# Loading the odd mixer's weights inside layer 0's block, and the last sum and norm inside layer 1's block

## The diff under test

The input weights of the odd mixer and the transposed norm vectors are loaded by SyncE in layer 0's block, behind the loop's last expert weights, once pair 14's up products are done; they have semaphores of their own, and the three w1/w3 slots change places, so that the two that the weights lie in are the ones free by then. The pairs loaded early in each mixer are therefore 1 and 2, and pair 0 comes later. The last sum and norm becomes a further part of layer 1's block: TensorE puts in the residual before the experts' rows land, the sample is summed on VectorE, ScalarE applies mean and deviation, VectorE the gain, GpSimd the bias of three tiles, and the last tile is finished and stored in halves.

```diff
-        W.load13(sp, 0)
         W.load13(sp, 1)
+        W.load13(sp, 2)
...
-                W.load13(sp, 2)
+                W.load13(sp, 0)
...
+class OddAhead:
+    def load(self, sp):
+        sp.dma_start(self.fgT, D["ln_ffn_g"][0].rearrange("(k p) -> p k", p=P), allow_slow_non_contiguous=True).then_inc(self.lnT_in, 16)
+        sp.dma_start(self.fbT, D["ln_ffn_b"][0].rearrange("(k p) -> p k", p=P), allow_slow_non_contiguous=True).then_inc(self.lnT_in, 16)
+        for c in range(3):
+            sp.dma_start(self.w[c], win[:, :, self.first[c]:self.first[c] + self.width[c]]).then_inc(self.w_in[c], 16)
...
...

+                sp.wait_ge(h_ps, PEELED)
+                after(sp)
...
+                pool.sem_inc(E.scattered, 1)
...
+def last_sum(nc, S, W):
+    def sync(sp):
+        sp.wait_ge(E.h_ps, PEELED)
+        sp.dma_start(g, S.d["ln_ffn_g"][1:2, :].to_broadcast([P, DM])).then_inc(ln_in, 16)
+        sp.dma_start(b, S.d["ln_ffn_b"][1:2, :].to_broadcast([P, DM])).then_inc(ln_in, 16)
+        sp.wait_ge(E.scattered, 1)
+        for t in (0, SAMPLE, 1, 2, 3):
+            sp.dma_start(y[0:ROWS[t], t, :, :], S.y_pairs[t * P:t * P + ROWS[t], :, :]).then_inc(y_in[t], 16)
...
+    def tensor(pe):
+        pe.wait_ge(E.x_scaled, NT)
+        product(0, ident, x_tok[:, 0, :], True, False)
+        pe.wait_ge(E.y_sb, E.pe_end * 2)
...
+        for t in FULL:
+            pe.wait_ge(d_weight, t + 1)
+            pe.wait_ge(y_in[t], 16)
+            product(t, weight[:, 2 * t, :], y[:, t, 0, :], False, False)
+            product(t, weight[:, 2 * t + 1, :], y[:, t, 1, :], False, True).then_inc(p_sum, 1)
+    def scalar(act):
...
+        for t in FULL:
+            act.wait_ge(d_var, t + 2)
+            alink(root(t, P))
+            alink(A.activation(shift[:, t:t + 1], minus[:, t:t + 1], ACT.Identity, scale=rstd[:, t:t + 1]))
+            for h in range(2):
+                A.activation(z[:, t, h * HALF:(h + 1) * HALF], bank[BANKS[t][h]][:], ACT.Identity,
+                             bias=shift[:, t:t + 1], scale=rstd[:, t:t + 1]).then_inc(a_norm, 1)
+    def vector(dve):
...
+        link(V.scalar_tensor_tensor(s, y[0:n, SAMPLE, 0, :], gates[0:n, SAMPLE, 0:1], x_tok[0:n, SAMPLE, :], ALU.mult, ALU.add))
+        link(V.scalar_tensor_tensor(s, y[0:n, SAMPLE, 1, :], gates[0:n, SAMPLE, 1:2], s, ALU.mult, ALU.add))
+        statistics(SAMPLE, [s[:, h * HALF:(h + 1) * HALF] for h in range(2)])
...
+        summed(0)
+        for t in range(1, NT - 1):
+            summed(t)
+            dve.wait_ge(a_norm, 2 * t)
+            V.tensor_tensor(z[:, t - 1, :], z[:, t - 1, :], g, ALU.mult).then_inc(d_gain, 1)
+        for h in range(2):
+            half = z[:, 3, h * HALF:(h + 1) * HALF]
+            dve.wait_ge(a_norm, 7 + h)
+            link(V.tensor_tensor(half, half, g[:, h * HALF:(h + 1) * HALF], ALU.mult))
+            V.tensor_tensor(half, half, b[:, h * HALF:(h + 1) * HALF], ALU.add).then_inc(d_out, 1)
+    def gpsimd(pool):
...
+            nc.gpsimd.tensor_tensor(z[:, t, :], z[:, t, :], b, ALU.add).then_inc(g_out, 1)
...
         S.slot13 = [weights(f"first{j}", [P, 2, W13 // 2]) for j in range(SLOT13)]
+        S.slot13 = [S.slot13[2], S.slot13[0], S.slot13[1]]
...
-            layer_block(nc, W, odd_mixer(nc, S, W), *moe(nc, S, W))
-        combine_last(nc, S, 1)
+            layer_block(nc, odd_mixer(nc, S, W), *moe(nc, S, W, nothing_ahead), last_sum(nc, S, W))
```

More of the change, by code:

```diff
@@ L850, in even_mixer, with __init__ @@
     return Part(sync, scalar, vector, gpsimd, tensor)
+class OddAhead:
+    def __init__(self, nc, ctx, S):
+        self.S, self.width, self.first = S, [AW, MW, MW], [0, AW, AW + MW]
+        front = Span(nc, "m1_", MAP["first"], MAP["first"] + 2 * W13)
+        self.w = [front(f"w{c}", [P, KT, n]) for c, n in enumerate(self.width)]
+        self.xT = front("xT", [P, KT, TOK])
+        self.fgT, self.fbT = front("ffn_gT", [P, KT]), front("ffn_bT", [P, KT])
+        self.w_in = [ctx.enter_context(nc.semaphore(f"odd_w_in{c}")) for c in range(3)]
+        self.lnT_in = ctx.enter_context(nc.semaphore("odd_lnT_in"))
+    def load(self, sp):
+        D = self.S.d
+        sp.dma_start(self.fgT, D["ln_ffn_g"][0].rearrange("(k p) -> p k", p=P), allow_slow_non_contiguous=True).then_inc(self.lnT_in, 16)
+        sp.dma_start(self.fbT, D["ln_ffn_b"][0].rearrange("(k p) -> p k", p=P), allow_slow_non_contiguous=True).then_inc(self.lnT_in, 16)
+        win = D["w_in_odd"][0].rearrange("(k p) n -> p k n", p=P)
+        for c in range(3):
+            sp.dma_start(self.w[c], win[:, :, self.first[c]:self.first[c] + self.width[c]]).then_inc(self.w_in[c], 16)
 def odd_mixer(nc, S, W):
@@ L856, in odd_mixer @@
     KEYS = SEQ + PAST + DEC
-    FIRST, FW = [0, AW, AW + MW], [AW, MW, MW]
+    FW = S.odd.width
     KPOS = [0, 128, 256, 384, SEQ + PAST]
     if True:
-        front, late, back = (Span(nc, "m1_", MAP["first"] + i * W13, MAP["first"] + (i + 2) * W13) for i in (0, 2, 4))
+        late, back = (Span(nc, "m1_", MAP["first"] + i * W13, MAP["first"] + (i + 2) * W13) for i in (2, 4))
         sb = late
@@ L869, in odd_mixer @@
         with Stage(nc, "m1w_") as wc, ExitStack() as inner:
-            w = [front(f"w{c}", [P, KT, FW[c]]) for c in range(3)]
-            xT = front("xT", [P, KT, TOK])
-            w_in = [wc.sem(f"w_in{c}") for c in range(3)]
+            w, w_in, fgT, fbT, lnT_w = S.odd.w, S.odd.w_in, S.odd.fgT, S.odd.fbT, S.odd.lnT_in
+            xT = S.odd.xT
             pc = inner.enter_context(Stage(nc, "m1p_"))
             pb, sem = back, pc.sem
-            ws = front("ws", [P, 4, P])
+            ws = pb("ws", [P, 4, P])
             gv = late("gv", [P, 2, MW])
@@ L881, in odd_mixer @@
             fg, fb = pb("ffn_g", [P, DM]), pb("ffn_b", [P, DM])
-            fgT, fbT = pb("ffn_gT", [P, KT]), pb("ffn_bT", [P, KT])
             fst, fmv, frs, fhalf, ftmp = pb("fst", [P, 12]), pb("fmv", [P, 2]), pb("frs", [P, 1]), pb("fhalf", [P, 1]), pb("ftmp", [P, 1])
             y_in = [sem("y_in0"), sem("y_in1")]
-            ln_w, lnT_w = sem("ln_w"), sem("lnT_w")
+            ln_w = sem("ln_w")
             d_sum, d_z, p_z, a_z, g_gain, g_tok = (sem(x) for x in ("d_sum", "d_z", "p_z", "a_z", "g_gain", "g_tok"))
@@ L924, in _ @@
             def _(sp):
-                win = D["w_in_odd"][0].rearrange("(k p) n -> p k n", p=P)
                 def load_y(t):
@@ L931, in load_y @@
                     sp.dma_start(yin[t % 2][0:n, :, :], S.y_pairs[t * P:t * P + n, :, :]).then_inc(y_in[t % 2], 16)
-                def load_w(c):
-                    sp.dma_start(w[c], win[:, :, FIRST[c]:FIRST[c] + FW[c]]).then_inc(w_in[c], 16)
                 load_y(0)
-                load_w(0)
                 load_y(1)
-                load_w(1)
-                load_w(2)
                 sp.dma_start(fg[:], D["ln_ffn_g"][0:1, :].to_broadcast([P, DM])).then_inc(ln_w, 16)
@@ L961, in alink @@
                     act.wait_ge(ach.sem, ach.inc(ins))
-                act.dma_start(fgT[:], D["ln_ffn_g"][0].rearrange("(k p) -> p k", p=P), allow_slow_non_contiguous=True).then_inc(lnT_w, 16)
-                act.dma_start(fbT[:], D["ln_ffn_b"][0].rearrange("(k p) -> p k", p=P), allow_slow_non_contiguous=True).then_inc(lnT_w, 16)
                 def turned_z(t):
@@ L1572, in odd_mixer, with moe @@
             return Part(sync, scalar, vector, gpsimd, tensor)
-def moe(nc, S, W):
+def moe(nc, S, W, after):
     bank, x_tok, ident, gates = S.bank, S.x_tok, S.ident("ident"), S.gates
@@ L1818, in moe @@
             going, g_cp, s_cp = es("going"), es("g_cp"), es("s_cp")
+            E = W.experts = State()
+            E.h_ps, E.y_sb, E.xT_sb, E.x_scaled, E.scattered = h_ps, y_sb, xT_sb, es("x_scaled"), es("scattered")
             def sync(sp):
@@ L1933, in tensor @@
                     down_products(b)
-                end = pe.value_load(meta[0:1, MAXB:MAXB + 1], min_val=PAIRS, max_val=NPAIR)
+                end = E.pe_end = pe.value_load(meta[0:1, MAXB:MAXB + 1], min_val=PAIRS, max_val=NPAIR)
                 with pe.Fori(PEELED, end, 1) as b:
@@ L1968, in scalar @@
                     if b < NT:
-                        A.activation(x_tok[0:ROWS[b], b, :], x_tok[0:ROWS[b], b, :], ACT.Copy, scale=ALPHA)
+                        A.activation(x_tok[0:ROWS[b], b, :], x_tok[0:ROWS[b], b, :], ACT.Copy, scale=ALPHA).then_inc(E.x_scaled, 1)
                 end = act.value_load(meta[0:1, MAXB:MAXB + 1], min_val=PAIRS, max_val=NPAIR)
@@ L2005, in moe @@
             return routing, Part(sync, scalar, vector, gpsimd, tensor)
[L2008 to L2114, removed]
@@ L2117, in layer_block, with product, alink, root @@
-def layer_block(nc, W, mixer, routing, experts):
+def last_sum(nc, S, W):
+    bank, x_tok, ident, gates, E = S.bank, S.x_tok, S.ident("ident"), S.gates, W.experts
+    sem = W.named("c_")
+    FULL, SAMPLE = range(NT - 1), NT - 1
+    BANKS = [(6, 7), (2, 3), (4, 5), (0, 1)]
```

(128 more changed lines are left out.)

## The computation

```python
# layer 0:  x = LN(ALPHA*x + even_mixer(x));  x = LN(ALPHA*x + hier_moe(x), ln_ffn[0])
# layer 1:  x = LN(ALPHA*x + odd_mixer(x));   y = LN(ALPHA*x + hier_moe(x), ln_ffn[1])
def odd_mixer(h, ...):
    cq, ckv, kpe, u, v = split_cols(h @ w_in, (256, 128, 32, 512, 512))     # w_in_odd: 1024 x 1440
    ...
def hier_moe(h, ...):   # each token: 2 of 32 experts, each (silu(x @ w1) * (x @ w3)) @ w2, weighted by its gates
    ...
def layernorm(x, g, b): # over the 1024 of a row
    return (x - mean) * rsqrt(var + 1e-5) * g + b
```

## Baseline

| | |
|---|---|
| median of 3 runs | 1171.64 us (1169.56 to 1176.83) |
| profiled execution: its own time, its span | 1169.13 us, 1167.3 us |
| mean granted TensorE clock | 0.937 |
| TensorE busy | 1016.5 us (87%) |
| VectorE, ScalarE, GpSimd busy | 388.2, 218.2, 120.8 us |
| moved by DMA | 276.70 MB, mean 237 GB/s |
| TensorE's wait for w1/w3 in both expert stages | 51.6 us |
| last scatter of layer 0 issued; first projection of the odd mixer | 522.81; 547.46 |
| last scatter of layer 1 issued; last store issued | 1125.14; 1163.86 |

### Profiler output for the unedited kernel

The page is one execution under the profiler, slowest core; times in us unless marked ns, Lnnn a source line. Parts: engine busy times, 40 slices in busy tenths (PEclk is TensorE's granted clock), DMA queues, the critical chain, the costliest instruction groups (busy, mean ns, idle before and its releaser), DMA issues. The chain is left out here.

```text
span 1167.3 us, 11907 instructions
## 1 busy us (share of the span) xinstructions
PE 1016.5 (87%) x4504; PEld 513.1 (44%) x4504; DVE 388.2 (33%) x1141; ACT 218.2 (19%) x523; POOL 120.8 (10%) x102
## 2 busy tenths in 40 slices
PE   6999999998999778887999779899889997787777
PEld 3355555457344223336455445554654432232322
DVE  0022225656112111114466454564731211111117
ACT  3022211120211001110333532221102111100100
POOL 0000000001111111112233220000011111011100
PEclk9999999997999989997999979998879999898988
DMA  9700007068899999949400029000849999999644
GB/s 326 274 1 1 1 7 293 1 222 333 319 419 419 419 420 421 419 173 321 161 4 3 4 95 374 27 19 19 331 159 403 420 419 420 422 420 414 246 164 170
DMA packets 66455, 276.70 MB, mean 237 GB/s; under 512 B 18930, under 2 KB 22995, under 8 KB 39968
## 3 DMA queue, kind: packets, MB, share of 16 engines
q1 hardware_dynamic: 50528, 252.99, 53.9%
q0 software_dynamic: 9856, 17.91, 4.1%
q10 hardware_dynamic: 6016, 5.06, 1.5%
HBM read 269.02 MB, written 24.72 MB: 252 GB/s over the span
## 5 line engine op out<-in xcount | busy, mean ns | idle before, releaser
L1894 PE MATMUL bank<-first,l_e_xT 128*64 128x512 f32 x1056 | 249.8, 628 | 51.6 <-DMA first<-in_expert_w 51.6
L1894 PEld LDWEIGHTS bank<-first,l_e_xT 128*64 128x64 f32 x1056 | 84.0, 145 | 213.0 <-issue 154.8
L1907 PE MATMUL bank<-second,l_e_hidT 128*64 128x512 f32 x528 | 122.2, 603 | 7.6 <-issue 7.1
L713 PE MATMUL bank<-m_w,m_xT 128*128 128x512 f32 x256 | 115.0, 605 | 1.5 <-ACT m_xp L523 1.5
L1980 DVE TENSOR_TENSOR l_e_hid<-l_e_sil,bank 128x256 f32<-128x256 f32 x33 | 13.9, 421 | 289.4 <-ACT l_e_sil L1957 289.4
L1209 PE MATMUL bank<-m_w,m_xT 128*128 128x512 f32 (+1 forms) x192 | 81.9, 582 | 7.8 <-ACT m_xT L971 7.8
L1957 ACT ACTIVATE l_e_sil<-bank 128x256 f32<-128x256 f32 x33 | 12.7, 383 | 376.7 <-PE bank L1894 376.7
L1989 DVE COPY l_e_y<-bank 128x512 f32<-128x512 f32 x66 | 45.6, 691 | 104.1 <-PE bank L1907 104.1
L713 PEld LDWEIGHTS bank<-m_w,m_xT 128*128 128x128 f32 x256 | 48.5, 194 | 59.5 <-issue 57.6
L1907 PEld LDWEIGHTS bank<-second,l_e_hidT 128*64 128x64 f32 x528 | 42.0, 138 | 65.1 <-issue 65.1
L1410 PE MATMUL bank<-m1a_wo,m1a_catP 128*128 128x512 f32 x128 | 60.5, 616 | 0.0
(11 more groups left out here) (338 smaller groups left out, 1103.9 us busy)
## 6 DMA issues: line engine op xcount, KB each, us to landing
first<-in_expert_w SPq DMA_DIRECT2D x132, 1024.0 KB, 23.7
second<-in_expert_w SPq DMA_DIRECT2D x66, 1024.0 KB, 24.7
m_w<-in_w_in_even SPq DMA_DIRECT2D x4, 2048.0 KB, 21.8
m_wo<-in_w_out_even SPq DMA_DIRECT2D x1, 4096.0 KB, 27.9
x_rows<-x_tok SPq DMA_DIRECT2D x8, 512.0 KB, 3.5
m_w<-in_w_in_odd SPq DMA_DIRECT2D x2, 2048.0 KB, 21.4
m1a_wo<-in_w_out_odd SPq DMA_DIRECT2D x1, 4096.0 KB, 13.0
c_y<-y_rows SPq DMA_DIRECT2D x4, 1024.0 KB, 10.4
```

Source lines behind the costliest of these rows:

```text
L713: mm = T.matmul(bank[c % 2][0:n, :], xT[:, k, t * P:t * P + n], w[c][:, k, :], start=(k == 0), stop=(k == KT - 1))
L1894: mm = T.matmul(UP_PS[SLOTS * c:SLOTS * (c + 1), :], xT[:, k, SLOTS * c:SLOTS * (c + 1)], W.w13(pair, c)[:, :, k, :], start=(k == 0), stop ...
L1907: mm = T.matmul(Y_PS[h][SLOTS * c:SLOTS * (c + 1), :], hidT[:, f, SLOTS * c:SLOTS * (c + 1)], W.w2(pair, c)[:, f, h * HALF:(h + 1) * HALF] ...
```

## A guess before measuring

The prediction took VectorE to bound the new last stage; 3.5 us gained at the seam and 8 at the end sum to 11.5, from 1171 to about 1159.5 us, range 1154 to 1166.

## Measured

The edit saved 1.2% of the run time.

The changed kernel took 1158.08 us (median of 4 runs, 1156.13 to 1166.00), the kernel before beside it 1174.24 us; the ratio is 0.988, interval 0.984 to 0.992. The execution that was profiled took 1156.27 us with a span of 1154.5 us, 12.8 us under the span of before. Timed again, beside another set of runs of before, the same kernel took 1164.91 us (median of 8), ratio 0.991 (0.988 to 0.994). So some 11 to 14 us are gone.

What follows compares the result with a forecast made beforehand.

Steps and rivals of the forecast that it cites:

- The two places: Seam from layer 0 to the odd mixer, 3.5 us gained, and the program's end, 8 us gained.
- The gain at the seam: Layer 0 to the odd mixer: late vector 3.7 us, y sooner 2, less 2 for the gather, net 3.5 us.
- a vector that came late: Odd mixer's start: ScalarE can't write xT until the second transposed norm vector lands, 3.7 us on the path.
- y rows that come sooner: Odd mixer's start: first tile of y no longer shares the queues with the weights, estimated gain 2 us.
- a held gather: Layer 0's last pair: early loads run beside its gather, could cost up to 6 us, charged 2.
- The gain at the end: Last sum and norm: 29.8 us before, 22.5 after, start 1.4 earlier, larger last store 0.5 back; gain 8 us.
- GpSimd's adds: Last stage: GpSimd adds three biases while VectorE bounds the stage; no time charged for them on VectorE's path.
- VectorE's start: Last stage: the start comes about 1.4 us earlier, without block end and barrier.
- the forecast's own count of passes: Last stage on VectorE: five statistics (10 us) and nine full passes (11.4) make 21.4 us, with hand-overs 22.5.
- The feared other side: Before the seam: gather and scatter held 6 us each, clock falls, GpSimd lags; about 1172 us, no separate chance given.

## Review

### Why the prediction was right, and where its sum was off

The kernel became 1.2% faster (ratio 0.988, again 0.991), at 1158 us where 1159.5 was forecast. The two places were right, and so was the total, but not the sizes: 3.5 us were forecast at the seam between layer 0 and the odd mixer and 8 in the last stage, 11.5 in all; the profiled pair shows 3.1 and 4.4, 7.5 in all, and 5.3 us elsewhere. That the total came so near is in part luck.

**Main cause.** Two stretches became shorter, and that is shown. The rebuilt last stage: from the issue of the last scatter to the end 42.2 us became 37.8. In four traces with it (the changed kernel twice, the new stage without the early loads, and with only the vectors loaded early) the stretch is 37.6 to 38.2 us, in three with the old stage 42.2 to 45.1. The seam, from the up products of layer 0's last pair to the end of the odd mixer's first projection: 47.2 us became 44.2 in the profiled pair, and over all traces 45.9 to 47.2 became 44.2 to 44.9. In times it shows less sharply. The new stage without the early loads took 0.995 of before (0.992 to 0.998), the early loads without the new stage 1.000 (0.997 to 1.003); but both also have the new order of the weight slots, which alone took 0.996 (0.994 to 0.999). Timed side by side, from that order alone to the whole change the median falls from 1169.90 to 1164.91 us, 5.0 us, and the two stretches of their traces shorten by 1.0 and 4.2.

**The gain at the seam was forecast at 3.5 us: 3.7 for a vector that came late, 2 for y rows that come sooner, less 2 for a held gather.** The net was close in the profiled pair (3.1; against the two other traces with the old seam, 45.9 us each, it is 1 to 2), and the terms cancel differently. The late vector was right: ScalarE, which writes the first tile turned for the projection, no longer waits for it and starts 1.1 us after TensorE began to turn the tile in place of 4.9. A term was missing: in the shorter gap TensorE keeps its clock, and the first projection takes 5.85 us, not 8.35, 2.5 us less (before, the granted clock was 0.50 in its first 4.9 us, behind 4.48 us without work); it takes 5.85 or 5.86 us in all five traces with early vectors and 7.28 or more in the three without. The y rows hardly came sooner: VectorE's first wait for them is 4.02 us after, 4.33 before. And the held gather was mis-sized: TensorE waited 2.3 us for it, and ran the 16 down products behind the wait in 5.29 us in place of 3.65, at a granted clock of 0.52 for its first 3.5 us; with the rest of the hand-over the last pair, start of its up products to its scatter, takes 17.8 us in place of 14.2. That is 3.5 us, not 2. With only the two 4 KB vectors loaded early and the weights left where they were, the gather landed in 2.2 us again, the last pair took 14.2 and the seam 40.8 us, and TensorE never waited for a weight. So 8 KB did the work at the seam, and the early weights, the visible part of the change here, cost 3.4 us of it. They aren't quite for nothing: left where they were, they delayed the mixer's constants and small weights (up to 19.0 us to land in place of 9.0), and TensorE waited 1.4 us for these later. Why a small gather suffers beside large loads: the Trainium skill, DMA: Bandwidth & Descriptors, Queues, rings and completion order, says that each DMA engine goes round the queues that have work and drains a whole packet before it changes. The direction agrees with the traces (2.2 us alone, 6.1 beside the mixer's weights, about 8 beside the experts' weights); that it is this mechanism no run here isolates.

**The gain at the end was forecast at 8 us; the stretch gave 4.4.** The steps that failed are GpSimd's adds, put at nothing on VectorE's path, and VectorE's start. VectorE bounds the stage, as forecast, but takes 24.0 us (1126.21 to 1150.21), not 22.5. Its first half-add of the last tile took 2.71 us in place of 0.69, because GpSimd's 2.72 us add of tile 2's bias ran over it. With that one GpSimd add left out the half-add took 0.69 us and the end 35.4 us in place of 37.8, so this is shown. VectorE's gains of tiles 1 and 2 took 1.77 and 1.69 us where that of tile 0 took 1.23, and each began while a GpSimd add ran; that these 1.0 us have the same cause is argued, since no run leaves those adds out. Without all three VectorE would need some 21 us (24.0 less 2.0 and 1.0), so the forecast's own count of passes was not too short. The Trainium skill states the rule in SBUF — State Buffer, SBUF: two separate sides: VectorE and GpSimd share a pair of ports by "an exclusive lock, not a bandwidth split", taken also by a VectorE operation with two SBUF inputs against a GpSimd operation that reads SBUF, and the one that starts later is blocked for the whole instruction. The trace agrees: VectorE's long half-add ends at 1148.87, 0.54 us after GpSimd's add ended at 1148.33. The start was also later than forecast: it was to come 1.4 us sooner than the old stage's first product, 7.5 us after the last scatter; VectorE waits for the sample's rows, the second of the stage's five loads, and begins 9.5 us after the scatter (1116.74 to 1126.21). The longer work (1.5 us) and the later start (2.0) make up nearly all of the miss of 3.6.

**Why the total still came out.** 7.5 of the 12.8 us in the profiled pair lie in the two stretches. The largest of the others is the even mixer with layer 0's routing, where the same products run and the first up product comes 4.3 us sooner; 3.9 of these are gone ahead of the first instruction that the change alters. Busy time by engine from the start to that product, before and after (columns: us, then busy us and instructions of TensorE, its weight loads, VectorE, ScalarE, GpSimd, then granted clock, DMA share, GB/s):

```profile
0.00:289.50 289.50, 268.70 (x1144) 150.86 (x1144) 104.12 (x372) 57.86 (x158) 4.51 (x9) 0.95 0.39 146
```

```profile
0.00:285.20 285.20, 264.90 (x1144) 149.24 (x1144) 104.12 (x372) 58.15 (x158) 4.53 (x9) 0.96 0.40 148
```

The same 1144 products take 3.8 us longer before. Much of that is one place, 100 to 130 us, where TensorE is busy without a gap in both kernels:

```profile
100.00:130.00 30.00, 30.00 (x94) 15.54 (x93) 2.73 (x11) 4.62 (x18) 0.00 (x0) 0.89 0.00 0
```

```profile
100.00:130.00 30.00, 30.00 (x102) 15.02 (x101) 5.31 (x24) 4.63 (x18) 0.00 (x0) 1.00 0.00 0
```

The mean granted clock is 0.89 before and 1.00 after, behind a few us of small products of the 32-row sample. This fall is in the profiled executions of the kernel before, of the new last stage alone, of the early loads alone and of the new slot order alone, and not in those of the other four. The other four are those that have both the early vectors and the new last stage. Whether the change has a hand in it or the executions happened to differ isn't settled; nothing that runs ahead of the fall was touched. The parts measured alone (0.995, and no difference) sum to less than the whole (0.991 and 0.988), but their intervals of 3 to 4 us each way are too wide to say that they interact. So: 5 to 7.5 us are shown to come from the two stretches, and the rest of the 11 to 14 us, some 4 to 9, stays without a shown cause; the new order of the weight slots and TensorE's clock are the candidates.

**The feared other side**, the gather and the scatter before the seam both held by 6 us, TensorE's clock falling in that gap, GpSimd's adds lagging and all given back, came in part: the gather took 6.1 us to land in place of 2.2, the clock fell behind it and GpSimd's adds held VectorE, but the last scatter took 2.7 us as before, as the weights were nearly in by then.

### What to carry to other kernels

Before moving a large load ahead, look for which of the loads at that point is waited for: here 8 KB of vectors were the wait and 5.9 MB of weights were not, and moved ahead these held a small gather that the last pair hung on. Then look at what the large load delays where it is left: here the mixer's constants, by 1.4 us. When a stage is shared out among engines, an elementwise operation given to GpSimd isn't free if VectorE reads two operands from SBUF on the critical path at that moment; keep GpSimd's share away from VectorE's last work. And where single parts are worth less than 1%, compare stretches between fixed points of the traces, over several traces: here 3.9 us of the difference between two executions lay ahead of all that was changed.

### What the runs showed of the hardware that wasn't expected

- TensorE's granted clock fell while the engine was busy without a gap: in 100 to 130 us it was 0.89 in one execution and 1.00 in another, with the same products. Half clock is 1.2 GHz of 2.4; small products of 32 rows or columns had gone before.
- A GpSimd add of 128x1024 elements took 2.33 to 2.35 us twice, begun beside VectorE's statistics on PSUM, and 2.72 the third time, begun while a VectorE product of two SBUF operands ran; VectorE's 128x512 add behind that took 0.69 us alone and 2.71 beside it.
- The transposed load of a 1024-element vector took 3.9 to 8.8 us in layer 0's last pair, and 9.6 and 16.4 us beside the mixer's weights, for 4 KB.
